# Sample tokens of a hybrid decoder layer as planned steps beside the last state-space unit, and an out-projection whose operands are fetched beside them

## The edit

The tail becomes steps of the plan. Their inputs may be loaded once the last projection has ended (`DEND`); the delta heads have an earlier rank than the state-space samples, and both a later one than unit 13. Updates of the sample states (`su`, `shu`) go to a ring `U` of the two PSUM banks 0 and 2 that the projection had, and the delta outputs to bank 1. The tiles of the samples get new places: `SRH`, `SXB`, `SXK` are doubled, `SXZ` stays single, `BZ` goes from two to one, the transposed states `HTS` from two of 2048 columns to two of 512, `XS2` from four to three. The weights `wo` are asked for once the last delta head is finished (`sfin 1`) and its state stores are done, the mixed activations in three parts as they come to be, the first residual rows by step `x2`; the barrier `p4` is gone.

```diff
+DEND = [(P, ('z', 13, k, 2, 0)) for k in (0, 1)] + [(P, ('fs', 13, j)) for j in (0, 1)]
+DFREE = [(V, ('zc', 13, k, q)) for k in (0, 1) for q in range(3)] + [(A, ('ft', 13, j)) for j in (0, 1)]
+
+
+def plan_sample_gdn(p):
+    r = period(13, 1) + 30
+    p.add(S, ('sin',), 0.6, r, DEND + [(S, ('spill', 7), 2.0)])
+    for h in range(8):
+        w = [(S, ('stl', h - 1), 5.0)] if h else [(S, ('sin',))]
+        if h >= 3:
+            w.append((S, ('sts', h - 3), 6.0))
+        p.add(S, ('stl', h), 0.1, r, w)
+    for g in (0, 1):
+        p.add(P, ('skt', g), 0.45, r, [(S, ('sin',), 5.0), (A, ('gend',))], 'R', (A, ('skt', g)))
+        p.add(A, ('sktq', g), 2.0, r, [(P, ('skt', g))])
+        p.add(A, ('skt', g), 0.6, r, [(A, ('sktq', g))])
+    p.add(A, ('slnk',), 0.6, r, [(A, ('sktq', 0)), (A, ('sktq', 1))], table='exp')
+    p.add(V, ('slnk',), 0.6, r, [(A, ('slnk',)), (V, ('gend',))])
+    p.add(A, ('skd',), 0.25, r, [(V, ('slnk',))], table='exp')
+    for g in (0, 1):
+        p.add(V, ('sdte', g), 1.4, r, [(V, ('slnk',)), (S, ('sin',), 6.0)])
+        p.add(A, ('sdt', g), 1.25, r, [(V, ('sdte', g))], table='exp')
+        p.add(P, ('sgram', g), 0.9, r, [(S, ('sin',), 5.0), (V, ('sdte', g))], 'R', (V, ('snt', g)))
+        p.add(V, ('snt', g), 0.7, r, [(P, ('sgram', g)), (A, ('sdt', g))])
+    p.add(S, ('snto',), 0.1, r, [(V, ('snt', 0)), (V, ('snt', 1))])
+    p.add(S, ('sub',), 0.1, r, [(S, ('snto',), 3.5), (P, ('y', 12, 15))])
+    p.add(V, ('sbase4',), 1.8, r, [(S, ('sub',), 3.5)])
+    p.add(V, ('sbase8',), 1.4, r, [(V, ('sbase4',))])
+    p.add(V, ('sbase16',), 4.0, r, [(V, ('sbase8',))])
+    p.add(S, ('spo',), 0.1, r, [(V, ('sbase16',))])
+    p.add(S, ('spb',), 0.1, r, [(S, ('spo',), 3.5)])
+    for g in (0, 1):
+        p.add(P, ('svt', g), 0.45, r, [(S, ('sin',), 5.0), (A, ('slnk',))], 'R', (A, ('svt', g)))
+        p.add(A, ('svt', g), 1.5, r, [(P, ('svt', g))])
+        p.add(P, ('sqt', g), 0.45, r, [(S, ('sin',), 5.0), (A, ('gend',))], 'R', (A, ('sqtq', g)))
+        p.add(A, ('sqtq', g), 2.0, r, [(P, ('sqt', g))])
+        p.add(P, ('sqk', g), 0.9, r, [(V, ('snt', g)), (P, ('sqt', g)), (A, ('sdt', g))], 'R', (V, ('sqk', g)))
+        p.add(V, ('sqk', g), 1.4, r, [(P, ('sqk', g))])
+    p.add(A, ('slnq',), 0.6, r, [(A, ('sqtq', 0)), (A, ('sqtq', 1))], table='exp')
+    for h in range(8):
+        g = h // 4
+        for i in range(4):
+            w = [(P, ('sks', h, i - 1))] if i else [(S, ('stl', h), 6.0), (V, ('sqk', g))] + ([(P, ('so', h - 2))] if h >= 2 else [])
+            p.add(P, ('sks', h, i), 0.9, r, w, None if i else 'R', (A, ('kqt', h)))
+        p.add(A, ('kqt', h), 0.35, r, [(P, ('sks', h, 3))])
+        w = [(A, ('kqt', h)), (A, ('svt', g))] + ([(P, ('sx', h - 2))] if h >= 2 else [(P, ('y', 12, 15))])
+        p.add(P, ('sktok', h), 0.15, r, w, 'R', (V, ('srh', h)))
+        p.add(V, ('srh', h), 0.36, r, [(P, ('sktok', h))])
+        w = [(V, ('srh', h)), (S, ('spb',), 3.5), (A, ('skd',))]
+        if h >= 2:
+            w += [(L, ('sxz', h - 2)), (P, ('so', h - 2))]
+        p.add(P, ('sx', h), 0.25, r, w, 'R', (A, ('sxk', h)))
+        p.add(A, ('sxk', h), 0.65, r, [(P, ('sx', h))])
+        w = [(A, ('sxk', h)), (V, ('sqk', g))]
+        if h == 0:
+            w += DFREE
+        elif h == 4:
+            w += [(V, ('sf5', 0))]
+        p.add(P, ('so', h), 0.5, r, w)
+        p.add(L, ('sxz', h), 3.6, r, [(A, ('sxk', h))] + ([(P, ('su', h - 1, 3))] if h else [(P, ('y', 12, 15))]))
+        for s4 in range(4):
+            w = [(L, ('sxz', h)), (A, ('skt', 1)), (P, ('sks', h, 3))]
+            if h == 0 and s4 < 2:
+                w += DFREE
+            p.add(P, ('su', h, s4), 0.9, r, w, 'U', (V, ('su', h, s4)))
+            p.add(V, ('su', h, s4), 1.4, r, [(P, ('su', h, s4))])
+        p.add(S, ('sts', h), 0.1, r, [(V, ('su', h, 3))])
+        if h % 4 == 3:
+            p.add(A, ('sfq', g), 2.0, r, [(P, ('so', h))])
+            p.add(V, ('sf1', g), 0.2, r, [(A, ('sfq', g)), (A, ('slnq',))])
+            p.add(A, ('sf2', g), 0.3, r, [(V, ('sf1', g))], table='exp')
+            p.add(V, ('sf3', g), 0.2, r, [(A, ('sf2', g))])
+            p.add(A, ('sf4', g), 0.3, r, [(V, ('sf3', g))], table='exp')
+            w = [(A, ('sf4', g)), (S, ('sin',), 6.0)] + ([(P, ('str', 0))] if g else [(P, ('y', 12, 15))])
+            p.add(V, ('sf5', g), 1.4, r, w)
+            p.add(P, ('str', g), 0.45, r, [(V, ('sf5', g))] + ([(S, ('smix', 0), 2.0)] if g else []), 'R', (A, ('str', g)))
+            p.add(A, ('str', g), 0.6, r, [(P, ('str', g))])
+            p.add(S, ('smix', g), 0.1, r, [(A, ('str', g))])
+
+    w = [(V, ('sf5', 1)), (S, ('sts', 7), 6.0), (S, ('sts', 6), 6.0), (S, ('sts', 5), 6.0)]
+    for q in range(4):
+        p.add(L, ('wo', q), 1.2, r + 50, w if q == 0 else [(L, ('wo', q - 1))])
+    p.add(S, ('mixg',), 0.2, r + 50, [(S, ('smix', 1), 2.5), (P, ('su', 7, 3)), (P, ('str', 1))])
...
+def plan_sample_ssm(p):
+    r = period(13, 1) + 60
+    p.add(S, ('sbcl',), 0.1, r, DEND + [(S, ('spill', 13), 2.0)])
+    p.add(S, ('x2',), 0.2, r + 50, [(S, ('spill', 13), 3.0), (S, ('ft', 13, 0), 3.0), (S, ('ft', 13, 1), 3.0), (V, ('fs', 13, 1))])
+    send = [(V, ('ym', 13, 15)), (S, ('ym', 13, 15), 2.0), (S, ('hend', 13), 2.0)]
+    p.add(S, ('ssl',), 0.4, r, send + [(S, ('spill', 13), 2.0)])
+    p.add(S, ('mixs',), 0.2, r + 50, send + [(P, ('y', 12, 15)), (P, ('y', 13, 15))])
+    for b in range(8):
+        w = [(S, ('hnl', b - 1), 5.0)] if b else DEND
+        if b == 1:
+            w.append((S, ('ssl',)))
+        elif b == 2:
+            w += [(P, ('sxt', 1)), (P, ('alp',))]
+        elif b >= 3:
+            w.append((S, ('hns', b - 3), 6.0))
+        p.add(S, ('hnl', b), 0.1, r, w)
+    p.add(P, ('sbt',), 0.25, r, [(S, ('sbcl',), 3.5)], 'R', (A, ('sbt',)))
+    p.add(A, ('sbt',), 0.4, r, [(P, ('sbt',))])
+    p.add(P, ('scb',), 0.45, r, [(S, ('sbcl',), 3.5)], 'R', (V, ('scb',)))
+    p.add(V, ('scb',), 0.4, r, [(P, ('scb',))])
+    for g in (0, 1):
+        p.add(P, ('sxt', g), 0.45, r, [(S, ('ssl',), 4.5)], 'R', (V, ('sxt', g)))
+        p.add(A, ('sxs', g), 0.6, r, [(P, ('sxt', g))])
+        p.add(V, ('sxt', g), 0.7, r, [(A, ('sxs', g))])
+    p.add(L, ('sae',), 2.5, r, [(S, ('ssl',), 4.5)])
+    p.add(P, ('alp',), 1.9, r, [(L, ('sae',))], 'R', (A, ('alp',)))
+    p.add(A, ('alp',), 0.3, r, [(P, ('alp',))], table='exp')
+    for q in range(4):
+        p.add(V, ('sme', q), 1.4, r + 2, [(S, ('ssl',), 5.0)])
+        p.add(A, ('smx', q), 0.62, r + 2, [(V, ('sme', q))], table='exp')
+    for g in (0, 1):
+        p.add(V, ('smd', g), 1.3, r + 2, [(A, ('smx', 2 * g + 1)), (A, ('smx', 2 * g)), (V, ('scb',))])
+        p.add(L, ('bz', g), 3.6, r, [(A, ('sbt',)), (S, ('ssl',), 4.5)] + ([(P, ('shu', 3, 3))] if g else []))
+    for b in range(8):
+        g = b // 4
+        for s4 in range(4):
+            k = 4 * b + s4
+            w = [(S, ('hnl', b), 6.0)] if s4 == 0 else [(P, ('sht', b, s4 - 1))]
+            if k >= 2:
+                w.append((P, ('syo', (k - 2) // 4, (k - 2) % 4)))
+            elif k == 1:
+                w.append((S, ('ssl',), 4.5))
+            p.add(P, ('sht', b, s4), 0.45, r, w, 'R', (A, ('sht', b, s4)))
+            p.add(A, ('sht', b, s4), 0.6, r, [(P, ('sht', b, s4))])
+            w = [(A, ('sht', b, s4))]
+            if s4 == 0:
+                w.append((A, ('syo', b - 2)) if b >= 2 else (V, ('y', 13, 14 + b)))
+            p.add(P, ('syo', b, s4), 0.9, r, w)
+            w = [(L, ('bz', g)), (V, ('sxt', g)), (A, ('alp',)), (P, ('sht', b, s4))]
+            if b == 0 and s4 < 2:
+                w += DFREE
+            p.add(P, ('shu', b, s4), 0.9, r, w, 'U', (V, ('shu', b, s4)))
+            p.add(V, ('shu', b, s4), 1.4, r, [(P, ('shu', b, s4))])
+        p.add(A, ('syo', b), 0.3, r, [(P, ('syo', b, 3)), (S, ('ssl',))])
+        p.add(S, ('hns', b), 0.1, r, [(V, ('shu', b, 3))])
+    for g in (0, 1):
+        w = [(A, ('syo', 4 * g + i)) for i in range(4)] + [(V, ('smd', g)), (A, ('sxs', g))]
+        p.add(P, ('syt', g), 0.45, r + 1, w, 'R', (V, ('sy', g)))
+        p.add(P, ('ssm', g), 1.9, r + 1, [(P, ('syt', g)), (V, ('sf5', 1))] + ([(V, ('sy', 0))] if g else []))
+        p.add(V, ('sy', g), 3.0, r + 1, [(P, ('syt', g)), (P, ('ssm', g))])
+        p.add(A, ('sysq', g), 1.2, r + 1, [(V, ('sy', g))] + ([(P, ('sym', 0))] if g else []))
+        p.add(A, ('syr', g), 1.2, r + 1, [(A, ('sysq', g))], table='exp')
+        p.add(P, ('sym', g), 0.45, r + 1, [(A, ('syr', g))] + ([(S, ('symo', 0), 2.0)] if g else []), 'R', (V, ('sym', g)))
+        p.add(V, ('sym', g), 0.7, r + 1, [(P, ('sym', g))])
+        p.add(S, ('symo', g), 0.1, r + 1, [(V, ('sym', g))])
...
 def make_order():
-    p = Plan({'D': 3, 'R': 3})
+    p = Plan({'D': 3, 'R': 3, 'U': 2})
     plan_start(p)
     plan_weights(p)
     for u in range(NU):
         plan_dense(p, u)
         (plan_gdn if UNITS[u][0] == 'g' else plan_ssm)(p, u)
+    plan_sample_gdn(p)
+    plan_sample_ssm(p)
```

(204 more changed lines are left out.)

415 lines of the change are left out of this document (235 added, 180 removed).

## The program it belongs to

```python
proj = rmsnorm(x) @ w_in
q, k, v = split(silu(causal_conv(qkv_raw)))          # 8 gated-delta heads, 128 x 128
S = S * g_last + k_dec^T v_new                       # chunk by chunk; samples start from a given S per sequence and head
o = rmsnorm(q_dec S + qk v_new) * silu(z_g)
xs, B, C = split(silu(causal_conv(xbc_raw)))         # 16 state-space heads of 64 x 128, 2 groups
h = h * a_last + (B decay)^T xdt                     # samples start from a given h
y = rmsnorm((scores xdt + c_dec h + D xs) * silu(z_s))
x = x + concat(o, y) @ w_out
x = x + (silu(rmsnorm(x) @ w_gate) * (rmsnorm(x) @ w_up)) @ w_down
```

## The kernel as it stood

| | us |
|---|---|
| median of the runs | 3235.86 (3226.76 to 3244.96) |
| profiled execution | 3247.14 |
| its span, slowest of 8 cores (core 3) | 3245.6 (others from 3193.7) |
| PE busy | 2737.6 (84%) |
| DVE busy | 1554.4 (48%) |
| ACT busy | 875.0 (27%) |
| POOL busy | 228.2 (7%) |
| chain that ended last | PE 72%, DVE 10%, DMA 6%, issue 5% |
| mean granted PE clock, core 3 | 0.910 |

### Profiler output for the unedited kernel

One profiled execution on the slowest core, in us unless ns is written; L12 is line 12 of the kernel. 1 busy time (PEld: TensorE's weight loads), 2 busy tenths in 40 slices (PEclk: granted clock), 3 DMA queues, 4 the chain that ended last, 5 costly groups with the idle time before them and its releaser, 6 DMA issues.

```text
span 3245.6 us, 56650 instructions; the slowest of 8 cores (3193.7 to 3245.6 us)
## 1 busy us (share of the span) xinstructions
PE 2737.6 (84%) x18700; PEld 1846.7 (57%) x18700; DVE 1554.4 (48%) x3450; ACT 875.0 (27%) x2278; POOL 228.2 (7%) x217
## 2 busy tenths in 40 slices
PE   4889889889989878878646684979999999999995
PEld 3667777677777757757534452444444444444442
DVE  4666666666666647647532331243223333322235
ACT  5634344444445333334210120020000000000003
POOL 2000000000000000000002100001110001111000
PEclk9889999999999979989766686989999999999998
DMA  9433344334234345555134358446665555666542
GB/s 231 90 68 58 58 68 61 59 52 76 49 61 70 48 32 50 49 57 50 25 106 126 110 156 174 102 72 78 78 75 62 51 61 66 79 78 78 63 42 117
DMA packets 516406, 250.40 MB, mean 77 GB/s; under 512 B 363641, under 2 KB 487445, under 8 KB 512410
## 3 DMA queue, kind: packets, MB, share of 16 engines
q0 software_dynamic: 307152, 105.00, 30.4%
q1 hardware_dynamic: 208974, 141.78, 18.5%
HBM read 302.02 MB, written 49.71 MB: 108 GB/s over the span
## 4 chain that ended last, share of the span: by engine, by line
PE 72%; DVE 10%; DMA 6%; issue 5%; ACT 2%; SPq 1%; POOL 1%; DVEq 1%; ACTq 0%; POOLq 0%
PE pb L1415 11%; PE pb L1411 11%; PE pb L1423 10%; PE pb L1043 10%; PE pb L1003 8%; PE pb L1077 4%; PE pb L1388 4%; PE pb L997 2%; DVE tmb L1896 2%; SPq L2563 1%; PE pb L1312 1%; DMA gbs<-GRd 1%; PE pb L1187 1%; DMA wo<-w_out 1%; PE pb L1346 1%
## 5 line engine op out<-in xcount | busy, mean ns | idle before, releaser
L1043 PE MATMUL pb<-hT,w 128*128 128x348 bf16 (+1 forms) x2976 | 504.1, 320 | 38.9 <-DVE K L1899 16.9
L1043 PEld LDWEIGHTS pb<-hT,w 128*128 128x128 bf16 x2976 | 296.9, 101 | 186.7 <-issue 43.2
L1411 PE MATMUL pb<-h2t,wg 128*128 128x512 bf16 (+1 forms) x2112 | 364.7, 326 | 1.3 <-DVE h2t L1896 1.3
L1896 DVE TENSOR_TENSOR fft<-sil,pb 128x512 bf16<-128x512 f32 x132 | 73.2, 555 | 609.6 <-PE pb L1415 609.6
L1415 PE MATMUL pb<-h2t,wu 128*128 128x512 bf16 (+1 forms) x2112 | 364.7, 326 | 0.0
L1423 PE MATMUL pb<-wd,fft 128*128 128x512 bf16 x1584 | 343.6, 379 | 7.1 <-DVE fft L1896 7.1
L1875 ACT ACTIVATE sil<-pb 128x512 f32<-128x512 f32 x132 | 64.8, 491 | 935.1 <-PE pb L1411 935.1
L1896 DVE TENSOR_TENSOR x<-x,pb 128x512 f32<-128x512 f32 x396 | 271.8, 688 | 84.1 <-PE pb L1423 83.5
L1411 PEld LDWEIGHTS pb<-h2t,wg 128*128 128x128 bf16 x2112 | 179.3, 98 | 169.9 <-issue 1.5
L1415 PEld LDWEIGHTS pb<-h2t,wu 128*128 128x128 bf16 x2112 | 178.9, 98 | 166.1
L1423 PEld LDWEIGHTS pb<-wd,fft 128*128 128x128 bf16 x1584 | 154.2, 98 | 193.0 <-issue 8.7
(11 more groups left out here) (372 smaller groups left out, 3883.3 us busy)
## 6 DMA issues: line engine op xcount, KB each, us to landing
w<-w_in POOLq DMA_DIRECT2D x52, 512.0 KB, 8.7
wd<-w_down POOLq DMA_DIRECT2D x11, 2048.0 KB, 21.7
wg<-w_gate POOLq DMA_DIRECT2D x44, 512.0 KB, 7.2
wu<-w_up POOLq DMA_DIRECT2D x44, 512.0 KB, 9.8
xs<-xin SPq DMA_DIRECT2D x17, 1024.0 KB, 5.9
xs<-xin SPq DMA_DIRECT2D x36, 256.0 KB, 3.3
y<-wd SPq DMA_DIRECT2D x9, 1024.0 KB, 3.9
gbc<-GRd SPq DMA_DIRECT2D x32, 256.0 KB, 4.7
```

The source lines that it names most:

```text
L1043: ins = pe.matmul(b[:, 0:n + 4], W3[:, kc, :], hT3[:, kc, t0:t0 + n + 4], start=(kc == 0), stop=(kc == 15))
L1411: ins = pe.matmul(b[:, 0:n], wg[:, kc, :], H2T3[:, kc, t0:t0 + n], start=(kc == 0), stop=(kc == 15))
L1896: done(dve.tensor_tensor(out, a, b, op), *what)
```

## On the chip

Change in run time: -4.0%.

The changed kernel takes 3106.9 us (median) against 3235.9 before: a ratio of 0.9601 (95% interval 0.9574 to 0.9628), 129 us or 4% less. The forecast was 3045 us with a range of 3005 to 3095, so the direction held and the size did not: two thirds of the 190 us came. In some executions the cores of one die ran at a lower clock and several per cent longer; every time in this document is of the other executions only, with their number where it is under three.

A forecast was written before the change was run, and what follows sets the result against it. The prediction took chains, not one engine, to bound the stretch before the out-projection: 260 us of TensorE work becomes about 225, 250 with gaps, so the out-projection starts 190 us earlier, giving 3045 us, range 3005 to 3095.

The forecast's parts named there:

- the 190 us: Start of the out-projection: forecast at about 1810 us instead of 1999.4, 190 us earlier.
- The kernel is bound by chains here, and TensorE's idle time is what can be had: Last projection matmul to out-projection, 1555.7 to 1999.4 us: chains bind, not one engine; TensorE 69 to 72% busy in serial samples.
- The fetch of the weights goes off the path since the delta part is over 70 us before the samples: Before the out-projection: TensorE's 35.1 us wait for weights goes, the delta part ending some 70 us before the samples.
- the transfers, some 250 us: Sample stage: 34 MB of states with 17 MB of weights at 204 GB/s, some 250 us, close behind TensorE.
- 260 us of TensorE's work become 225 at a clock of 0.8: Stretches 1556 to 1963 us: at 90% occupancy, a granted clock near 0.8 makes TensorE's 260 us about 225.
- The 0.83 that the estimate took: Granted clock where TensorE was 94% busy, taken as the basis for expecting near 0.8 at 90% occupancy.
- 25 us of gaps: Sample stage: gaps bring the forecast 225 us of TensorE's work to 250.
- The two kinds of samples fill each other's waits: Samples: delta heads and state-space samples fill each other's waits, such as GpSimd's 3.6 us for each head.
- Out-projection and feed-forward part stay: After the samples: the out-projection's 126.2 us and the feed-forward part stay unchanged.
- The forecast's other side, that shared banks and SyncE's order eat the gain: Samples: shared three-bank ring and SyncE's ordered list stretch every head, about 3240 us; within 2%: 0.03, slower: 0.01.
- 225 + 25: Sample stage: about 225 us of TensorE's work, or 250 with the gaps.

## Afterwards

### Why the direction was right and the size was not

The main cause of the gain of 129 us is that the chains of waits of the sample tokens no longer run alone: delta heads and state-space samples run beside each other and beside unit 13, the last state-space unit of the prompt tokens. From the last projection matmul to the last matmul of the out-projection, the median core took 568.1 us before and 438.2 after. The samples alone were over after 403.1 us before. With the fetch of the weights put back behind them they were over after 284.0, 119 us earlier, and the whole kernel was as fast (3099.9 us) as with the early fetch.

How much of this is overlap: with both overlaps taken away again, the samples begun only after unit 13 and the two kinds of samples one after the other, but the new order, the doubled buffers and the early fetch left in, it took 514.7. So 76.5 us are the overlaps, with what the fetch costs them already taken off. They stand in for each other: the start beside the unit is worth 40.9 us where the kinds run in turn and 16.0 where they run side by side, the side-by-side run 60.5 or 35.6. The fetch is in these figures too, as it meets something else in each run: 28 us of the samples where both overlaps run, some 25 us of the out-projection where only the start beside the unit was taken away. The other 53.4 us are mostly 38.2 of the weights' wait (38.4 us on the median core before and 0.2 when everything ran in turn with the early fetch) and 13.9 us of shorter samples by order and buffers. In that serial run the early fetch seems nearly free: the state-space samples with the fetch beside them took 149.3 us on core 3, against 145.9 before without it, though their order had changed as well.

The cause of the shortfall of some 60 us is shown for a third to a half of it. With the samples side by side, the fetch of the weights asked for at 1781 us takes the DMA engines from the states. With only a sixteenth of the weights fetched, and as many matmuls run on them, the samples ended after 284.7 us instead of 312.9, 28 us earlier, and the whole kernel took 3086.8 us, 20 less.

Point by point:

- *The kernel is bound by chains here, and TensorE's idle time is what can be had.* Right. Of the stage's shrinking from 443.6 to 324.3 us on core 3, idle time of TensorE is 106 us and busy time 13.
- *The fetch of the weights goes off the path since the delta part is over 70 us before the samples.* This step failed. The delta part was over early enough (83.8 us on the median core) and nothing waited for the weights. But the wait turned into a longer state store, 29.1 us against 11.0 with small fetches, and a longer load, 12.6 against 6.6. With the fetch put back behind the samples the kernel took 3099.9 us (ratio 0.9573, 0.9548 to 0.9599), no more than the 3106.9 with it early: the early fetch is worth nothing once the samples run side by side. It took 28.2 us from the samples and saved a wait that was then 20.8 us. The forecast had named the transfers, some 250 us, as close behind TensorE, and then did not ask what happens where two of them fall on the same 70 us.
- *260 us of TensorE's work become 225 at a clock of 0.8.* Mis-sized. They were 250.8 at 0.71. Busy time followed the clock about as the forecast had it (234.8 us at 0.77 with small fetches, 217.5 at 0.81 with the state stores cut too); what was wrong is the clock. It was 0.68 in the 103 us in which unit 13 and the first steps of the samples run, where TensorE was busy 73% of the time, 0.74 where it was busy 89%, and 0.63 to 0.74 from 1770 us on, beside the fetch, where small fetches gave 0.93 to 1.00. The 0.83 that the estimate took was of one stretch of 40 us. A part of this may be a price of the early start: with the samples begun only after unit 13 (one run) the same matmuls took 217.1 us on core 3, at 0.77 and 0.79, and the samples ended after 302.4 us on the median core instead of 312.9. But the fetch fell later there too, and why the clock was higher was not tried.
- *25 us of gaps.* Mis-sized: 73.5 us. 28.3 lie in the first 103 us. Unit 13 alone had 27.7 before, in 69.8 us and with 202 matmuls where these 103 us hold 380, so the overlap did fill gaps here, but it did not close them, and it stretched unit 13 from 67.8 to 100.8 us (median core). 24.8 lie between 1770 and 1827 us, where the transfers collide.
- *The two kinds of samples fill each other's waits.* Right, and measured: 35.6 us, or 60.5 without unit 13 beside them.
- *Out-projection and feed-forward part stay.* Right: from the first out-projection matmul to the end it is 1246.2 us before and 1248.3 after on core 3.
- *The forecast's other side, that shared banks and SyncE's order eat the gain,* did not come. SyncE's order shows twice in the chain of waits: at 1645 us, where a store of 12.5 us and a load of 6.7 follow each other, and from 1770 to 1827 us, where two stores and a load do, 28.4 us with small fetches and 55.2 with the whole ones.

Sum, core 3: 225 + 25 was forecast, 250.8 + 73.5 measured, 74.3 more. The fetch is 39.3 of it (28 of some 63 on the median core): 23.2 of the gaps and 16.1 of the busy time. The other 35 us are 25 of gaps and 10 of a lower clock than forecast, which small fetches leave in place. Of these only the part that the state stores hold was tried: with the stores cut to a sixteenth the samples ended 14 us earlier. What would shorten the first 103 us stays open.

### What to carry to other kernels

A fetch that is moved off the end of a stage into it is free only if the DMA engines have room there: look at the DMA share of the stretch where it will fall, and at the ring of buffers whose store and load it will stretch. The state-space samples alone had a DMA share of 0.48 before and took 145.9 us, and 148.7 with the fetch beside them; the two kinds side by side had 0.65 before the fetch began, and it cost them 28 us. Overlaps are not additive. Before adding two gains, ask whether each fills the same idle time; here 41 and 61 us made 77 together. And a clock seen in the densest 40 us of a stage is not the clock of the whole stage.

### What the runs showed of the hardware

- A 128 KB store took 31.4 us when it was asked for behind 1 MB state stores and beside the fetch of 8 MB of weights in bf16, 4.8 us right after a state store without the fetch, and 2.0 us by itself. In 16.4 of the 31.4 us SyncE was still at the instruction that asks for it. Size did not protect the small transfer, and the last one of a stage held up the next.
- In the 29 us of one state store the packets of the weights' queue took 82.8% of the DMA engines' time and moved 3.52 MB, those of the states' queue 30.1% and 2.10 MB (the time of each packet is added up, so the two can pass 100%). The transfer that converts from f32 to bf16 had the larger part, though both moved.
- TensorE's busy time is no fixed sum: the same 1168 to 1170 matmul records of the stage took 264.0 us at a mean granted clock of 0.67, 250.8 at 0.71, 234.8 at 0.77 and 217.5 at 0.81. The levels are 1.2 and 2.4 GHz, and the mean tells how the stage was divided between them. The Trainium skill, TensorE: Matmul & The Clock Gate, section What's actually happening, has the same two levels, the low one when cold or idle and the high one once matmuls are sustained. The trace agrees at the ends: 0.50 in the 36 us in which TensorE waited for the weights before, 1.00 in 31 us of the run with small fetches in which it was busy 86% of the time. In between the busy share does not give the clock: begun after unit 13, the stage was busy 72% of 302.4 us at 0.77 and 0.79, and in the changed kernel 77% of 324.3 us at 0.71.
